# Compressing key and value blocks with both halves of the span as 128 stationary columns

### What is the reference?

```python
def compress(k, pe, w1, w2):          # CMP_BLOCK 32, CMP_STRIDE 16, HEAD_DIM 64, N_KV 2
    n_cmp = (s - CMP_BLOCK) // CMP_STRIDE + 1                     # 63
    idx = np.arange(n_cmp)[:, None] * CMP_STRIDE + np.arange(CMP_BLOCK)[None, :]
    blk = k[:, idx] + pe[None, None, :, None, :]
    blk = blk.transpose(0, 1, 3, 2, 4).reshape(b, n_cmp, g, CMP_BLOCK * dh)
    return jax.nn.gelu(blk @ w1) @ w2                             # w1: 2048 x 64
```

### What was edited?

w1 is laid out anew: its 128 stationary columns are 64 outputs of the first 16 taps and 64 outputs of the last 16. Its 128 rows are 64 dimensions times two groups of 8 taps. Each block buffer holds every token once: partitions 0 to 63 taps 0 to 7 of each stride, partitions 64 to 127 taps 8 to 15, for both heads side by side and two position columns (130 columns). Rows 0 to 63 of the result are the early half of a span, rows 64 to 127 the late half, and the sum of the two, one column apart, is the product. The sum is made in one `gelu()` for keys and values together, in step 4.

```diff
     for late in range(2):
         for g in range(N_KV):
+            src = ps[HEAD_DIM * g:HEAD_DIM * (g + 1), 6 + b, :].rearrange("p (n s l) -> p s l n", s=2, l=TAPS)[:, late]
+            dst = blk[v][HEAD_DIM * late:HEAD_DIM * (late + 1), :, CMP_W * g + n * b:CMP_W * g + n * (b + 1)]
             yield engine.activation(dst, src, ACT.Copy) if b == 0 else engine.tensor_copy(dst, src)
@@ compress(v)
-            for g in range(N_KV):
-                cols = slice(P * v + CMP_W * g, P * v + CMP_W * (g + 1))
-                for l in range(CMP_STRIDE):
-                    ins = pe.matmul(ps[0:HEAD_DIM, 0, cols], w1[:, v, l, :], blk[v][g][:, l, :], start=l == 0,
-                                    stop=l == CMP_STRIDE - 1)
+            for l in range(TAPS):
+                ins = pe.matmul(ps[:, 0, BLK_W * v:BLK_W * (v + 1)], w1[:, v, l, :], blk[v][:, l, :], start=l == 0, stop=l == TAPS - 1)
@@ ScalarE
-            if n in (3, 5):
-                gelu(n // 5)
+            if n == 4:
+                gelu()
+        def gelu():
+            act.wait_ge(cmp_part, 2)
+            act.activation(late_taps[:, :, :].rearrange("p v c -> p (v c)"), ps[HEAD_DIM:P, 0, 0:2 * BLK_W], ACT.Copy).then_inc(gelu_a, 1)
+            act.wait_ge(gelu_d, 6)
+            act.activation(gelu_t[:, :, :], gelu_t[:, :, :], ACT.Tanh, scale=float(np.sqrt(2 / np.pi))).then_inc(gelu_a, 1)
@@ VectorE, gelu(), ahead of the same five operations as before
+            dve.wait_ge(gelu_a, 1)
+            dve.tensor_tensor(pos_b[:, :], late_taps[:, :, BLK_W - 1], pos_a, ALU.add).then_inc(gelu_d, 1)
+            for v in range(2):
+                dve.scalar_tensor_tensor(out=gelu_x[:, v, :]..., in0=heads[:, :, 0:N_CMP],
+                                         scalar=pos_b[:, v:v + 1], in1=late[:, :, 1:], op0=ALU.add, op1=ALU.add).then_inc(gelu_d, 1)
@@ slots
-    range(0, 3), range(3, 7), range(7, 15), range(15, 18), (18,), ...
+    range(0, 3), range(3, 7), (7, 8, 9, 10, 11, 12, 13, 14, 17), range(15, 17), (18,), ...
```

More of the change, by code:

```diff
@@ L27 @@
 CMP_W = SEQ // CMP_STRIDE
+TAPS = CMP_STRIDE // 2
+BLK_W = N_KV * CMP_W + 2
 WIN_T = WINDOW // P + 1
@@ L88 @@
 S_START, S_A, S_KV, S_CMP, S_H, S_PM, S_GATE, S_ATT, S_ROPE, S_MG, S_GA = (
-    range(0, 3), range(3, 7), range(7, 15), range(15, 18), (18,), (19,), (20,), range(21, 25), (25,), (26,), (27,))
+    range(0, 3), range(3, 7), (7, 8, 9, 10, 11, 12, 13, 14, 17), range(15, 17), (18,), (19,), (20,), range(21, 25), (25,), (26,), (27,))
 HI_KB, LO_KB = (153, 157, 161, 48), (165, 169, 173, 52)
@@ L174, in hybrid_block @@
     gelu_t = place("gelu_t", 41, [HEAD_DIM, 2, N_KV * N_CMP], f32)
+    late_taps = place("late_taps", 42, [HEAD_DIM, 2, BLK_W], f32)
     junk = place("junk", 20.5, [P, D_MODEL], bf16)
@@ L352, in evict_blocks @@
         engine.wait_ge(tp_mm, i + 1)
[L353 to L356, removed]
+        for late in range(2):
             for g in range(N_KV):
-                src = ps[HEAD_DIM * g:HEAD_DIM * (g + 1), 6 + b, CMP_STRIDE * skip:CMP_STRIDE * (n - drop)] \
-                    .rearrange("p (n l) -> p l n", l=CMP_STRIDE)
-                dst = blk[v][g][HEAD_DIM * half:HEAD_DIM * (half + 1), :, at:at + w]
+                src = ps[HEAD_DIM * g:HEAD_DIM * (g + 1), 6 + b, :].rearrange("p (n s l) -> p s l n", s=2, l=TAPS)[:, late]
+                dst = blk[v][HEAD_DIM * late:HEAD_DIM * (late + 1), :, CMP_W * g + n * b:CMP_W * g + n * (b + 1)]
                 yield engine.activation(dst, src, ACT.Copy) if b == 0 else engine.tensor_copy(dst, src)
@@ L469, in _ @@
         one = slice(HEAD_DIM, HEAD_DIM + 1)
-        pool.wait_ge(cmp_zero, 7)
+        pool.wait_ge(cmp_zero, 5)
         pool.memset(full(qb[one, :, :]), 1.0).then_inc(rows_made, 1)
@@ L1336, in compress @@
             pe.wait_ge(tp_dve, v + 1)
-            pe.wait_ge(cmp_zero, 2 * v + 2)
+            pe.wait_ge(cmp_zero, v + 1)
             pe.wait_ge(kvf_made, TT + WIN_T)
-            for g in range(N_KV):
-                cols = slice(P * v + CMP_W * g, P * v + CMP_W * (g + 1))
-                for l in range(CMP_STRIDE):
-                    ins = pe.matmul(ps[0:HEAD_DIM, 0, cols], w1[:, v, l, :], blk[v][g][:, l, :], start=l == 0,
-                                    stop=l == CMP_STRIDE - 1)
+            for l in range(TAPS):
+                ins = pe.matmul(ps[:, 0, BLK_W * v:BLK_W * (v + 1)], w1[:, v, l, :], blk[v][:, l, :], start=l == 0, stop=l == TAPS - 1)
             ins.then_inc(cmp_part, 1)
@@ L1375, in _ @@
         gate_unit(U_GA)
-        pe.wait_ge(gelu_d, 10)
+        pe.wait_ge(gelu_d, 8)
         for v in range(2):
```

49 lines of the change are left out of this document (23 added, 26 removed).

### What did one profiled run look like?

How to read it: one execution, slowest core, us unless ns; L and a number is a source line. 1 busy time by engine, 2 the same in 40 slices (tenths; PEclk the granted TensorE clock), 3 DMA queues, 4 the chain that set the end, 5 groups by cost and what they waited for, 6 DMA issues and landing times.

```text
span 360.0 us, 4614 instructions; the slowest of 8 cores (358.2 to 360.8 us)
## 1 busy us (share of the span) xinstructions
PE 324.4 (90%) x1570; PEld 244.2 (68%) x1570; DVE 283.9 (79%) x512; ACT 186.5 (52%) x312; POOL 25.8 (7%) x53
## 2 busy tenths in 40 slices
PE   4477989999889989999999899977999999999993
PEld 1355767889778745677767564425888888888882
DVE  3589999499983789998989884957688888877773
ACT  2544443122362645685847420335687787766651
POOL 2000000300400095000000000000000000000000
PEclk9999999999999999999999999986788888888887
DMA  6999991870399999999953699999999999994001
GB/s 171 317 335 309 316 325 60 273 254 2 113 290 295 320 300 329 336 307 292 326 217 122 191 274 326 310 279 356 296 345 328 336 333 342 314 328 141 0 0 58
DMA packets 31848, 91.49 MB, mean 254 GB/s; under 512 B 2957, under 2 KB 7757, under 8 KB 31698
## 3 DMA queue, kind: packets, MB, share of 16 engines
q1 hardware_dynamic: 31298, 89.62, 77.7%
q0 software_dynamic: 528, 1.59, 1.6%
HBM read 90.67 MB, written 0.52 MB: 253 GB/s over the span
## 4 chain that ended last, share of the span: by engine, by line
issue 36%; PE 24%; DVE 22%; DMA 7%; ACT 4%; SPq 3%; POOL 1%; DVEq 0%; POOLq 0%; ACTq 0%
DMA ada<-in_w_ada_t 7%; PE ps L1364 4%; PE ps L1547 4%; DVE junk L790 3%; PE ps L1342 2%; DVE kvf L908 2%; DVE pt_lo L1034 2%; PE ps L1513 2%; DVE negm L996 2%; DVE junk L815 2%; SPq L417 2%; DVE t_cos L884 1%; PE ps L1461 1%; PE ps L1330 1%; DVE h_lo L850 1%
## 5 line engine op out<-in xcount | busy, mean ns | idle before, releaser
L780 DVE TENSOR_TENSOR w_lo<-raw,w_hi 128x1024 fp32r<-128x1024 f32 x64 | 77.5, 1224 | 19.6 <-ACT w_hi L525 19.5
L525 ACT ACTIVATE w_hi<-raw 128x1024 fp32r<-128x1024 f32 x64 | 67.3, 1058 | 33.4 <-PE ps L1200 27.3
L1198 PE MATMUL ps<-kv_hi,h_hi 128*128 128x512 f32 (+2 forms) x104 | 38.0, 366 | 15.7 <-DVE kv_lo L853 15.7
L790 DVE SCALAR_TENSOR_TENSOR junk<-raw,silu 128x1024 bf16<-128x1024 f32 x32 | 39.1, 1221 | 0.9
L1200 PE MATMUL ps<-kv_hi,h_lo 128*128 128x512 f32 (+2 forms) x104 | 37.0, 356 | 0.0
L1199 PE MATMUL ps<-kv_lo,h_hi 128*128 128x512 f32 (+2 forms) x104 | 37.0, 356 | 0.0
L1198 PEld LDWEIGHTS ps<-kv_hi,h_hi 128*128 128x128 f32 x104 | 19.9, 192 | 21.1 <-DVE h_lo L850 16.8
L1364 PE MATMUL ps<-raw,h_own 128*128 128x512 f32 x64 | 30.6, 600 | 0.3 <-ACT gate_a L685 0.3
L1198 PE MATMUL ps<-w_hi,h_hi 128*128 128x512 f32 x64 | 29.1, 455 | 1.3 <-DVE h_lo L1149 1.3
L1199 PE MATMUL ps<-w_lo,h_hi 128*128 128x512 f32 x64 | 28.6, 447 | 0.0
L1200 PE MATMUL ps<-w_hi,h_lo 128*128 128x512 f32 x64 | 28.5, 445 | 0.0
(11 more groups left out here) (263 smaller groups left out, 653.4 us busy)
## 6 DMA issues: line engine op xcount, KB each, us to landing
raw<-in_w_fc SPq DMA_DIRECT2D x64, 512.0 KB, 13.2
raw<-in_w_ada_t SPq DMA_DIRECT2D x32, 512.0 KB, 11.1
raw<-in_w_main SPq DMA_DIRECT2D x24, 512.0 KB, 11.0
ada<-in_w_ada_t SPq DMA_DIRECT2D x16, 512.0 KB, 13.5
xt<-in_x_t SPq DMA_DIRECT2D x8, 512.0 KB, 14.6
raw<-in_w_out SPq DMA_DIRECT2D x8, 512.0 KB, 5.8
kv_raw<-in_w_kv SPq DMA_DIRECT2D x8, 396.0 KB, 14.3
raw<-in_w_br_pool SPq DMA_DIRECT2D x4, 512.0 KB, 16.9
```

The lines of the kernel that those rows point to most:

```text
L525: act.activation(w_hi[SPLIT_OF[n]][:, :], w[:, :], ACT.Copy).then_inc(unit_hi, 1)
L780: dve.tensor_tensor(w_lo[SPLIT_OF[n]][:, :], landed(dve, ("unit", n))[:, :], full(w_hi[SPLIT_OF[n]][:, :]), ALU.subtract) \
L790: dve.scalar_tensor_tensor(out=junk[:, :], in0=w[:, :], scalar=0.5, in1=silu[:, :], op0=ALU.mult, op1=ALU.mult, accum_out=col).then_inc(la ...
L1198: pe.matmul(dst, wh, mh, start=start, stop=False, skip_group_check=skip)
```

### How fast was the old version?

| | us |
|---|---|
| median of 3 runs | 362.6 (362.36 to 362.66) |
| the profiled execution | 362.94 |
| span of its slowest core, core 4 | 360.8 |
| spans of the 8 cores | 358.2 to 360.8 |
| TensorE busy, share of the span | 90% |
| VectorE busy | 79% |
| ScalarE busy | 52% |
| mean DMA rate | 254 GB/s |

### What happened to the run time?

The kernel now needs 1.1% less time.

| | before | after |
|---|---|---|
| median, us | 362.6 | 359.2 |
| ratio after / before | | 0.989 (0.987 to 0.991) |
| the profiled execution | 362.94 | 359.12 |
| span of its slowest core | 360.8 (core 4) | 357.3 (core 1) |
| the same pair on another chip, medians | 362.7 | 357.7, ratio 0.987 (0.985 to 0.989) |

What follows compares the result with a forecast made beforehand. TensorE's work bounds the end, TensorE then VectorE the stage before; TensorE's 0.95 + 4.02 us, passed through one gelu and four pieces, move the rotation 4.5 us: 362.6 - 4.5 = 358.1 us, 8 in 10 within 357.0 to 360.2.

Steps and rivals of the forecast that it cites:

- The bound: Stage between 100 and 131 us: decided by TensorE first and VectorE last, so both must move.
- Copies, -0.95: Key-block copies ahead of value groups 2 and 3: ScalarE's four take 1.4 us instead of 2.35, ending 0.95 us earlier.
- Products, -4.02: The compression's two products on TensorE: 1.87 us each instead of 3.88, saving 4.02 us for both (3.8 to 4.2).
- the old 0.061 us: Each old compression product instruction: its 0.061 us agrees with about 62 ns the sequencer can spend on each matmul.
- gelu, 3.2 us: VectorE's single gelu replacing two of 1.69 us: 3.2 us long (2.5 to 3.5), over at 118.1.
- The rotation, -4.5: Query rotation on VectorE, behind gelu and four late pieces: starts at 123.3 instead of 127.80, 4.5 us earlier (3.9 to 5.3).
- later stages shift as a whole: From the rotation to the end: operations and order unchanged, loads in time, so the 4.5 us reach the end.
- rival (4): TensorE's pause before the query transposes grows from 1.09 to about 1.6 us and lowers the clock: up to 3 us, 361.1; 3%.
- (1): The clock's fall to 0.81 keeps its time, so more work runs at full clock: 0.9 us more gained, 357.2; 12%.
- (2): Gate and attention unit loads become the bound: gain about 2.5 us, 360.1 (8%), or none, 362.6 (2%).
- (3): Stationary loads of 128 columns are not hidden: 0.190 us per instruction, 3.04 us per product, total 360.5; 5%.
- (5): The new products bring the fall to 0.81 forward to attention's start at 131.6: up to 21 us slower, 379; 3%.

Runs made afterwards that it cites:

- kernel with 64 stationary columns: Kernel after, each compression product written as 16 products of 130 columns with 64 stationary columns instead of 8 with 128: 358.4 us, ratio 0.988.
- before with six pieces ahead: Kernel before, only VectorE's order changed: six late pieces ahead of the first gelu, a seventh ahead of the second: 365.8 us on the third chip, 361.1 on the fourth.
- one line of VectorE's order: Kernel after with VectorE's one gelu in step 6 instead of 4, six late pieces ahead of it and two behind: 356.7 us, ratio 0.983.
- spare products: Kernel after plus six unused 128 x 128 products in TensorE's pause before the query transposes: 357.8 us (second chip), 361.9 (third), 358.6 (fourth).
- products twice: Kernel after with each of the two compression products run twice into the same place: 361.8 us, ratio 0.998.
- copies twice: Kernel after with each of the eight copies of key blocks made a second time, to spare space: 360.9 us, ratio 0.994.

### Why was the prediction right, and where not?

**The bound.** TensorE and then VectorE had to move, and both did. VectorE's order alone is stopped by TensorE after 1.6 us of time, and the change left 1.7 us at the query transposes to the order. The last key groups were over at 118.56 + 1.12 = 119.68, which is 25.7 us behind the first key transposes; the 120.7 predicted is 26.0 on that count.

**Copies, -0.95.** Measured 0.84 (7.65 - 6.81). ScalarE's four took 1.54 us, not 1.4. VectorE's took 1.72, the upper end of what was given, but had started earlier and ended first.

**Products, -4.02.** Mis-sized: 1.79 us each instead of 1.87, which saves 2 x 2.09 = 4.18. The scaled end of the bounds, 1.77, was the right one. Besides, a term was missing. Before, the start of the last u products lies 105.21 - 104.14 = 1.07 us ahead of the product, now 103.59 - 102.61 = 0.98; and the four transposes behind it took 109.58 - 109.09 = 0.49 us, now 105.82 - 105.38 = 0.44. Both are 1.07 and 0.49 again with 64 stationary columns in the new layout. A product of 64 columns thus costs 0.14 us at its ends, where TensorE changes between 64 and 128 stationary columns, 0.28 for two. The Trainium skill, page "TensorEngine Tiling (Array Packing)", section "Key Properties", says that a change of tiling mode drains the engine; the trace agrees with a cost of this size, though it doesn't show the drain itself. TensorE's total up to the third selected-key group was then 0.84 + 4.18 + 0.28 = 5.3 us: its start stands at 111.73 - 94.02 = 17.71 now and stood at 117.72 - 94.70 = 23.02.

**What an instruction costs.** The prediction set the old 0.061 us down to the sequencer. The Trainium skill, page "TensorE: Matmul & The Clock Gate", section "Wait — 56ns, not 53.3ns?", says that with hardware decode off the sequencer spends about 62 ns on each matmul, which binds short ones. The figure is near, but the traces speak against this cause: with 64 stationary columns two instructions start 0.01 us apart, and a pair every 0.110 us is one instruction per 0.055. In these traces the price goes by the moving columns: 0.1225 us for 144, 0.112 for 130, 0.11 for 128 with 64 or 128 stationary ones. For 64 it is 0.058 (the distance of starts in the trace of before), where 0.112 x 64 / 130 = 0.055. So the row scaled by its columns, not the sequencer, prices both versions. The 1.73 us that the prediction worked out for the columns alone by that page, an estimate, is near the 1.79 measured.

What the change gains on TensorE follows from that. Before, every product filled 64 of the 128 columns of the array with its outputs, and the other half had none. Now each moving column gives the early and the late outputs at once. Of the 2.09 us per product, 64 x 0.055 - 1.79 = 1.7 are the second half of the array, 64 x 0.003 = 0.2 are the short instructions, and the remaining 0.15 or so lies at the first and last instruction. The kernel with 64 stationary columns has nearly all of it, 1.93 us, as it also fills both halves, by two instructions side by side. Both heads side by side on one half alone was not run; by these prices its 32 instructions would take 32 x 0.112 = 3.6 us, an estimate.

**gelu, 3.2 us.** Measured 117.01 - 113.88 = 3.13, from a start 113.88 - 112.33 = 1.55 us behind the end of the key group (1.5 was worked out). Four pieces took 122.15 - 117.01 = 5.14 instead of 5.2.

**The rotation, -4.5.** Measured -4.96. The deciding term had the right chain and was 0.46 us too small, of which TensorE's 5.3 instead of 4.97 is 0.34, gelu with its start and pieces 0.08, and the rest rounding. The pause before the query transposes was to be 1.6 us and is 1.52.

**To the end, "later stages shift as a whole".** This is the step that failed in the profiled run, on core 1. From the scores to the last TensorE instruction it takes 219.0 us on core 4 before (355.07 - 136.12) and 219.1 on core 1 after (351.27 - 132.17), and no wait of TensorE is for a load. The longest waits of TensorE after, each with its us in total, times, longest:

```profile
PE ps L1202 <- DVE kv_lo L845: 13.2, 6, 7.0
...
PE ps L1394 <- ACT q_st L618: 1.5, 1, 1.5
```

On core 1 the loss came ahead of the scores: rival (4), a pause that turns the clock down, happened on one core of eight. It was priced at up to 3 us, at 3%, and costs 1.6 on a core that meets it. Since the slowest core sets the time, even one of eight counts. In the other runs of after on the first chip no trace was taken, so that this is why their times stand above the other chip's is possible but not shown, and the intervals of the two chips (3.1 to 4.6 and 3.9 to 5.3 us) overlap. That 358.1 lies between the two medians, 359.2 and 357.7, is in part luck: the rotation gained 0.46 us more than worked out, and the profiled run lost 1.0 behind it.

**The other rivals.** (1) The reduction to 0.81 came on core 4 at 226.3 us (first row below), 5.9 earlier than on the same core before (232.2), while the scores came 5.4 earlier. On six cores of each profile it came 96 to 99 us behind their scores, before and after; on the other two only in the MLP, behind 250 us. It moved with the work, and gave nothing besides. Core 4, then core 1:

```profile
224.00:228.00 4.00, 4.00 (x10) 1.82 (x9) 3.93 (x10) 2.11 (x2) 0.00 (x0) 0.92 1.06 333
...
228.00:232.00 4.00, 4.00 (x10) 1.79 (x9) 3.77 (x6) 0.62 (x1) 0.00 (x0) 0.92 1.00 328
```

(2) No load became the bound. (3) The stationary loads are 0.190 us each, and the product runs at 0.112, so they are hidden:

```profile
L1344 PEld LDWEIGHTS ps<-kc,w x16: 188/190/192, 103.5 to 105.2; 128*128 128x128 f32 x16
```

(5) In the profiles of the first, second and fourth chip no core showed 0.81 ahead of the branch and output projections. On the third it did, but there it fell ahead of the compression's first product, and it did so with the old 64-column products as well (before with six pieces ahead, core 6: fall between 100 and 104 us, first product at 105.08), so the new products did not bring it. The run of 371.9 us, two cores at a mean of 0.84, has no trace.

### What carries over to other kernels?

In these traces a matrix product costs its moving columns, whether its outputs fill the array or half of it: give the idle half outputs of the same moving columns, as wider stationary columns or as a second product beside the first. Longer instructions in place of short ones gained little here, 0.2 of 2.1 us. When two engines stand near each other at a milestone, work out which will be late next, and look there for work that fits into the other's pause; here one line of VectorE's order gave 1.7 us at the query transposes on top of a change of layout. And weigh a pause of 1.5 us on TensorE by its worst core, since on eight cores a rare drop of the clock can decide the time.

### What did the runs show of the hardware, not expected?

- The clock of single cores fell to half 1.4 us behind a pause of 1.52 us, for some 3.4 us, and cost 1.6 us; other cores with the same program and the same pause stayed at full clock.
- Single cores were at 0.50 in earlier stages too, before the change and after it, for instance core 4 before at 48 to 52 us and core 1 in the fourth chip's profile with spare products at 56 to 60 (mean clock 0.58 over each of the two stretches). Cores that met it at 54 to 60 us started their key transposes some 2 us behind the others.
- Two products of 64 stationary columns on different halves of the array overlap: they start 0.01 us apart and a pair of 130 moving columns takes 0.110 us, against 0.112 for one of 128 stationary columns.
- Changing between 64 and 128 stationary columns cost 0.09 us on the way in and 0.05 on the way out.
- The reduction to 0.81 came between 226 and 235 us on most cores of the first chip, before and after, and behind 250 us on two of each profile. On the third chip, on the cores that met it, it came between 24 and 28 us or between 100 and 104, and the MLP then ran at 1.00. In four profiles (spare products on the second and fourth chip, products twice, copies twice) cores 4 and 5 never showed it, and their spans are 339 to 344 us.
